# A gated delta-rule recurrence regrouped: 64 tokens by sixteen heads per item instead of 128 tokens by eight

## The diff under test

An item becomes 64 tokens (`TC = 64`) by all sixteen heads (`QN = 8` pairs), again 16 items. A head's scores are 64x64 instead of 128x128, two heads share the partitions of a score tile, and the inverse ends with the 64-block: the joining to 128 (`pT64`, `pX64`, and copies and additions around it) is gone. The right side AK·V + A·S is summed in one accumulator and copied once. There is one state for all heads, handed on from each item to the next. The factors per feature (k_k, k_a, r_k), which were ScalarE's scale and bias, VectorE's scalar operand or folded into TensorE's weights, are multiplied in by GpSimd (`kr`, `ta`, `t`, `rr`). Loads and stores of an item are 1024 rows of 64 tokens instead of 512 rows of 128. The blocks of N on the diagonal are copied from the N kept in SBUF instead of from PSUM. The order of steps within an iteration is changed on VectorE and ScalarE.

```diff
-        NG = 2
-        GP = RH // 2 // NG
-        GH = 2 * GP
-        ITEMS = NT * NG
+        TC = DH
+        ITEMS = TP // TC
+        QN = RH // 2
+        SN = QN // 2
+        GH = 2 * SN
...
-        BG = Order(sem("sc_pool"), "kp:s rk:s b:s rkm:i sum:o o:o R:s", AHEAD, -3, ITEMS + 1, ITEMS)
+        BG = Order(sem("sc_pool"), "kr:s ta:s t:s kp:s rk:s rr:s b:s rkm:i sum:o o:o R:s", AHEAD, -3, ITEMS + 1, ITEMS)
...
-                    pool.wait_ge(BA.sem, BA.of("t", s))
+                    pool.wait_ge(in_a[s % 2], 64 * (s // 2 + 1) + START)
+                    if s:
+                        pool.wait_ge(BV.sem, BV.of("kkn", s - 1))
+                        pool.wait_ge(BA.sem, BA.of("sq", s - 1))
+                    tt(f_kr[:, :, :], f_in["k"][:, s % 2, :, :], per_feature("rwkv_k_k"), ALU.mult).then_inc(BG.sem, BG.turn("kr", s))
...
+                    tt(f_t[:, :, :], f_in["a"][:, s % 2, :, :], per_feature("rwkv_k_a"), ALU.mult).then_inc(BG.sem, BG.turn("ta", s))
...
+                    tt(f_t[:, :, :], f_t[:, :, :], per_token(c_oka[:, 0:QN]), ALU.add).then_inc(BG.sem, BG.turn("t", s))
...
+                    tt(f_rk[:, :, :], f_rk[:, :, :], per_feature("rwkv_r_k"), ALU.mult).then_inc(BG.sem, BG.turn("rr", s))
...
-            def scores(b, left, right):
-                for q in range(GP):
-                    for e in range(2):
-                        ins = mm(PS[:, b + e, P * q:P * q + P], left[half(e), q, :], right[half(e), q, :], start=True, stop=True)
+            def scores(first, left, right):
+                for j in range(SN):
+                    for b in range(2):
+                        for e in range(2):
+                            ins = mm(PS[half(b), e, at_slot(j, first)], left[half(e), 2 * j + b, :], right[half(e), 2 * j + b, :], start=True, stop=True)
                 return ins
...
-                    for h in range(GH):
-                        ins = mm(PS[half(1), 2, DH * h:DH * h + DH], g_N[half(0), n % 2, h, DH:P], i_Xa[half(0), h, :], start=True, stop=True)
-                    ins.then_inc(BP.sem, BP.turn("pT64", n))
...
+                    for j in range(SN):
+                        for e in range(2):
+                            for b in range(2):
+                                ins = mm(PS[half(b), 6 + e, at_slot(j, SN * TC)], g_AK[half(b), n % 2, SN * e + j, :], turned(t_V, n % 3, b, e, j),
+                                         start=(j == 0), stop=False, skip_group_check=True)
+                    ins.then_inc(BP.sem, BP.turn("pAV", n))
...
-                    for e in range(2):
-                        for q in range(GP):
-                            h = GP * e + q
-                            ins = mm(PS[:, 6, DH * h:DH * h + DH], i_XT[:, h, :], q_rhs[:, e, q, :], start=True, stop=True)
+                    for h in range(GH):
+                        for b in range(2):
+                            ins = mm(PS[half(b), 6, at_slot(h)], i_XT[half(b), h, :], q_rhs[half(b), h, :], start=True, stop=True)
                     ins.then_inc(BP.sem, BP.turn("pU", n))
...
-                    for q in range(GP):
-                        ins = stt(f_kk[:, q, :], f_in["k"][:, s % 2, q, :], vec("rwkv_k_k", GP * (s % NG) + q), f_ns[:, q, :], ALU.mult, ALU.mult)
-                    ins.then_inc(BV.sem, BV.turn("kkn", s))
+                    tt(f_kk[:, :, :], f_kr[:, :, :], f_ns[:, :, :], ALU.mult).then_inc(BV.sem, BV.turn("kkn", s))
```

More of the change, by code:

```diff
@@ L2843, in decoder_step @@
[L2843 to L2847, removed]
+        i_XT = room("i_XT", [P, GH, TC])
+        arenas["regions"][0] = base["h"]
+        q_rhs, q_u = room("q_rhs", [P, GH, DH]), room("q_u", [P, GH, DH])
@@ L2871, in decoder_step @@
         QV = Steps(sem("e_dve"), [f"{x}.{v}" for v in range(VP) for x in "ta sa sw sb s1 vk s2 tr y".split()] + "mu1 mu2 yc yw yb ye yg yt".split())
-        s_kept = [buf[half(0), :, :, :].rearrange("v e q k -> v (e q k)") for buf in (q_rhs, q_u)]
+        s_kept = [buf[half(0), :, :].rearrange("v h k -> v (h k)") for buf in (q_rhs, q_u)]
         d_bd = {m: nc.alloc_sbuf_tensor_at(f"d_bd{m}", [P, P], F32, offset=free_at["v"] + 2048 + 512 * i) for i, m in enumerate((2, 4, 8, 16))}
@@ L2889, in decoder_step, with score_banks, per_token, per_feature @@
         GM = Steps(sem("b_masks"), [f"bd{m}{x}" for m in (2, 4, 8, 16, 32, 64) for x in "ab"] + ["strict"] + [f"{x}{m}" for m in (1, 2, 4, 8, 16) for x in ("lev", "up")]
-                   + "incl cen kk2 wkk ones reset wrk XT Xa S".split())
+                   + "incl cen s64a s64b i64a i64b ones reset XT S".split())
         VM = Steps(sem("b_ic_done"), "i0 l0 l1 l2 l3 l4 cen oka".split())
         quad = lambda i: slice(32 * i, 32 * i + 32)
-        item = lambda n: (n // NG, n % NG)
         wide = lambda ap: ap.rearrange("p q t -> p (q t)")
[L2896 to L2901, removed]
+        bank = lambda b: PS[:, b, :].rearrange("p (q t) -> p q t", q=QN)
+        by_head = lambda ap: ap.rearrange("p (e s) t -> p e s t", e=2)
+        by_slot = lambda ap: ap.rearrange("p (s b) t -> p b s t", b=2)
+        LOW, HIGH = slice(0, SN * TC), slice(SN * TC, 2 * SN * TC)
+        def score_banks(cols):
+            return PS[:, 0:2, cols].rearrange("p e (s t) -> p e s t", t=TC)
+        def per_token(ap):
+            return ap.rearrange("p (q o) -> p q o", o=1).broadcast_to([P, QN, TC])
+        def per_feature(name):
+            return per_token(vecs[:, VEC[name]:VEC[name] + QN])
         def per_col(name):
@@ L2907, in every, with every_head @@
             return mask[:, :].rearrange("p (o t) -> p o t", o=1).broadcast_to([P, n, mask.shape[1]])
+        def every_head(mask):
+            return mask[:, :].rearrange("p (e s t) -> p e s t", e=1, s=1).broadcast_to([P, 2, SN, TC])
         def state_rows(state, j):
@@ L2975, in scan_sync @@
                                      s_kept[g].rearrange("v (h k) -> v h k", k=DH)).then_inc(SC["s_out"], 16)
-                if 0 <= o < ITEMS - NG:
-                    c, g = item(o)
+                if 0 <= o < ITEMS - 2:
                     sp.wait_ge(BG.sem, BG.of("o", o))
-                    sp.dma_start(tile(mix2[W4 * g:W4 * g + W4, P * c:P * c + P]), q_o[o % 2][:, :, :]).then_inc(out_st[o % 2], 16)
-            sp.wait_ge(SC["s_out"], 16 * NG + START)
+                    sp.dma_start(tile(mix2[:, TC * o:TC * o + TC]), q_o[o % 2][:, :, :]).then_inc(out_st[o % 2], 16)
+            sp.wait_ge(SC["s_out"], 16 * SG + START)
             sp.wait_ge(e_out, 16 * 4 + START)
@@ L3004, in levels_gpsimd @@
             GM.chain(pool, nc.gpsimd.tensor_scalar(m_cen[:, :], m_bd64[:, :], -1.0 / DH, None, ALU.mult), "cen")
-            kk = vecs[:, VEC["rwkv_k_k"]:VEC["rwkv_k_k"] + 2 * GP]
-            GM.chain(pool, tt(c_kk2[:, :], kk, kk, ALU.mult), "kk2")
-            GM.chain(pool, tt(w_kk[:, :, :], every(m_bd64, 2 * GP), c_kk2[:, :].rearrange("p (k o) -> p k o", o=1).broadcast_to([P, 2 * GP, P]), ALU.mult), "wkk")
+            for name, dst, src in (("s64", m_s64, m_strict), ("i64", m_i64, m_incl)):
+                for b, x in enumerate("ab"):
+                    GM.chain(pool, nc.gpsimd.tensor_copy(dst[half(b), :], src[half(b), half(b)]), name + x)
             GM.chain(pool, pool.memset(m_reset[:, :, :], 1.0), "ones")
@@ L3045, in scan_gpsimd @@
             pool.sem_inc(SC["region"], 1)
[L3046 to L3049, removed]
+            GM.chain(pool, pool.memset(i_XT[:, :, :], 0.0), "XT")
+            GM.chain(pool, pool.memset(q_S[:, 0, :, :], 0.0), "S")
             for k in range(-3, ITEMS + 1):
@@ L3071, in scan_gpsimd @@
                     pool.wait_ge(BA.sem, BA.of("rkc", i))
-                    tt(g_RK[:, i % 2, :, :], g_RK[:, i % 2, :, :], every(m_incl, GH), ALU.mult).then_inc(BG.sem, BG.turn("rkm", i))
+                    tt(g_RK[:, i % 2, :, :], g_RK[:, i % 2, :, :], every(m_i64, GH), ALU.mult).then_inc(BG.sem, BG.turn("rkm", i))
                 if o == ITEMS - 1:
                     pool.wait_ge(QV.sem, QV["yt"] + START)
-                    pool.wait_ge(BG.sem, BG.of("o", ITEMS - NG))
+                    pool.wait_ge(BG.sem, BG.of("o", ITEMS - 2))
                     split_w(pool, 0, plan["out1"][0], KT, sum(plan["out1"]) + 1)
@@ L3125, in level_X, with turned @@
                     for r in range(4):
-                        ins = mm(PS[quad(r), 3, 32 * h:32 * h + 32], i_X[quad(r), j % 2, 1, h, :], i_T[quad(r), h, :], start=True, stop=True)
+                        ins = mm(PS[quad(r), 2, 32 * (GH + h):32 * (GH + h) + 32], i_X[quad(r), j % 2, 1, h, :], i_T[quad(r), h, :], start=True, stop=True)
                 return ins
-            part = lambda h, a, b: PS[half(b), 6 + a, DH * h:DH * h + DH]
-            state = lambda j: q_S[:, j % NG, (j // NG) % 2, :, :]
-            nothing = m_incl[half(1), 0:DH]
+            def turned(buf, i, b, e, j):
+                return buf[half(b), i, P * j + DH * e:P * j + DH * e + DH]
+            state = lambda j: q_S[:, j % 2, :, :]
```

(123 more changed lines are left out.)

304 lines of the change are left out of this document (110 added, 194 removed).

## The program it belongs to

```python
kk = heads((k * k_k).astype(f32))
kk = kk / jnp.maximum(jnp.sqrt(jnp.sum(kk * kk, axis=-1, keepdims=True)), 1e-12)
k = k.astype(f32) * (1.0 + (a - 1.0) * k_a.astype(f32))
y, s_new = wkv7_scan(rh, heads(decay), kh, vh, -kk, kk * ah, s0)
# wkv7_scan, for each token:
#   S = S * w + (S @ a)[..., None] * b + v[..., None] * k ;  y = S @ r
mu = jnp.mean(y, axis=-1, keepdims=True)
var = jnp.mean(jnp.square(y - mu), axis=-1, keepdims=True)
y = ((y - mu) * lax.rsqrt(var + GN_EPS)).reshape(B, T, D) * ln_w + ln_b
bonus = jnp.sum(rh * kh * r_k, axis=-1, keepdims=True) * vh
y = (y + bonus.reshape(B, T, D)) * g
```

## Baseline

| | |
|---|---|
| median of three runs | 3156.05 us |
| profiled execution, its span | 3145.1 us |
| PE / PEld busy | 2974.7 us (95%) / 2792.1 us (89%) |
| DVE / ACT / POOL busy | 1597.1 (51%) / 959.8 (31%) / 1335.8 us (42%) |
| recurrence, about 1793 to 2290 us of the span | 16 items, one every 27.3 to 29.4 us once the pipeline is full |
| granted clock in the recurrence | 0.71, then 0.83 in its first 94 us, 1.00 after that |

### One profiled run, no edit

How to read it: one execution, slowest core, us unless ns; L and a number is a source line. 1 busy time by engine, 2 the same in 40 slices (tenths; PEclk the granted TensorE clock), 3 DMA queues, 4 the chain that set the end, 5 groups by cost and what they waited for, 6 DMA issues and landing times.

```text
span 3145.1 us, 73222 instructions
## 1 busy us (share of the span) xinstructions
PE 2974.7 (95%) x32144; PEld 2792.1 (89%) x32144; DVE 1597.1 (51%) x2130; ACT 959.8 (31%) x1668; POOL 1335.8 (42%) x1016
## 2 busy tenths in 40 slices
PE   7999988899999999999999889999889999999997
PEld 6988955889999999988999877878788999999997
DVE  4232255358666651256322156788625876664125
ACT  5132165342111121024211157666534211111112
POOL 2322310336777743351423223333233677774331
PEclk9999999999999999999999989999999999999999
DMA  3344354322333243203422313222152222324311
GB/s 111 112 131 123 120 165 150 103 91 71 81 82 115 82 135 142 55 27 152 156 90 92 106 47 101 69 61 74 45 177 81 81 77 73 109 80 142 142 39 69
DMA packets 341418, 311.19 MB, mean 99 GB/s; under 512 B 35304, under 2 KB 302004, under 8 KB 339965
## 3 DMA queue, kind: packets, MB, share of 16 engines
q1 hardware_dynamic: 324650, 274.91, 29.1%
q10 hardware_dynamic: 16466, 31.83, 2.7%
HBM read 212.24 MB, written 94.06 MB: 97 GB/s over the span
## 4 chain that ended last, share of the span: by engine, by line
PE 83%; DVE 9%; issue 3%; ACT 3%; DMA 2%; SPq 0%; ACTq 0%; POOL 0%; DVEq 0%
PE PS L727 26%; PE PS L888 25%; PE PS L1791 7%; PE PS L569 3%; PE PS L3114 2%; PE PS L3120 1%; PE PS L2608 1%; PE PS L3126 1%; PE PS L3108 1%; PE PS L3104 1%; PE PS L3234 1%; PE PS L2106 1%; DVE act_lo L2801 1%; PE PS L3100 1%; PE PS L2114 1%
## 5 line engine op out<-in xcount | busy, mean ns | idle before, releaser
L727 PE MATMUL PS<-act_hi,w_hi 128*128 128x344 f32 x1800 | 577.8, 321 | 24.9 <-DVE act_lo L3039 10.8
L706 POOL CAST w_hi<-w_raw 128x1024 fp32r<-128x1024 f32 (+1 forms) x118 | 131.0, 1110 | 1059.8 <-issue 461.5
L727 PE MATMUL PS<-act_lo,w_hi 128*128 128x344 f32 x1800 | 575.1, 319 | 0.0
L727 PE MATMUL PS<-act_hi,w_lo 128*128 128x344 f32 x1800 | 574.7, 319 | 0.0
L888 PE MATMUL PS<-T,wq_S 128*128 128x258 f32 x2880 | 365.9, 283 | 0.0
L888 PE MATMUL PS<-act_hi,wq_A 128*128 128x258 f32 x1920 | 364.5, 282 | 0.0
L727 PEld LDWEIGHTS PS<-act_hi,w_hi 128*128 128x128 f32 x1800 | 339.1, 188 | 28.6 <-issue 19.9
L888 PEld LDWEIGHTS PS<-T,wq_S 128*128 128x128 f32 x2880 | 354.7, 189 | 0.0
L727 PEld LDWEIGHTS PS<-act_hi,w_lo 128*128 128x128 f32 x1800 | 339.1, 188 | 0.0
L727 PEld LDWEIGHTS PS<-act_lo,w_hi 128*128 128x128 f32 x1800 | 339.0, 188 | 0.0
L888 PEld LDWEIGHTS PS<-act_hi,wq_A 128*128 128x128 f32 x1920 | 305.5, 190 | 0.0
(11 more groups left out here) (651 smaller groups left out, 6169.8 us busy)
## 6 DMA issues: line engine op xcount, KB each, us to landing
hidd<-hid_out SPq DMA_DIRECT2D x44, 516.0 KB, 3.3
w_raw<-in_ffn_w_gate_dram SPq DMA_DIRECT2D x44, 512.0 KB, 4.8
w_raw<-in_ffn_w_up_dram SPq DMA_DIRECT2D x44, 512.0 KB, 6.1
w_raw<-in_ffn_w_down_dram SPq DMA_DIRECT2D x32, 512.0 KB, 4.2
hid_in<-hidd SPq DMA_DIRECT2D x28, 516.0 KB, 7.0
proj<-stage ACTq DMA_DIRECT2D x24, 516.0 KB, 2.7
xT<-xkeep SPq DMA_DIRECT2D x3, 4128.0 KB, 12.4
rw<-z_st SPq DMA_DIRECT2D x24, 516.0 KB, 2.9
```

The source lines that it names most:

```text
L706: nc.gpsimd.tensor_copy(w_hi[:, u, 0:kts, :], w_raw[:, u, 0:kts, :]).then_inc(w_hi_done, 1)
L727: mm = nc.tensor.matmul(PS[:, 3 * u + c, 0:CH], w[:, u, kt, :], x[:, kt, CH * c:CH * c + CH], start=(kt == 0 and part == 0), stop=(kt == k ...
```

## Expected

TensorE's queue was taken to set the recurrence's period; with TensorE at 22 us, VectorE near 23 and exposed handovers, items of about 28.3 us become 24.7, 3.6 x 16 = 58 us off: 3098 us, 8 in 10 between 3074 and 3130.

## On the chip

New time over old: 1.0246, so slower.

The kernel after takes 3231.11 us (median of four runs, 3226.76 to 3234.75) where the kernel before, run beside it, takes 3154.83: ratio 1.0246, 95% interval 1.0225 to 1.0266. The change makes it slower by about 76 us. In the two profiled executions, 87.6 us apart, the first item's u is copied at 1857.1 us before and 1855.7 after, the last item's at 2277.1 and 2359.2: the loss lies in the recurrence. The period of an item, from the second copy of u on VectorE to the fifteenth, thirteen items on, went from 28.33 to 34.74 us.

What follows compares the result with a forecast made beforehand.

Steps and rivals of the forecast that it cites:

- TensorE's work: Layer 2's recurrence, per item: TensorE's busy time falls by some 5 us, from 26.9 at full clock to 22.
- score groups and quadrant products: TensorE, per item: four score groups from 1.09 to 0.6 us each, 2.0 saved; right-side inverse 1.93 to 1.2, saving 0.7.
- The busy times of the others in a late item: Late recurrence items: VectorE from 25.0 to about 23 us, ScalarE 19.8 to about 17, GpSimd 11.1 to about 15.
- With TensorE at 22 and VectorE near 23 ... I take 24.7 us per item: Late recurrence items: with handovers no long matmul group hides, the period is 24.7 us; 3.6 x 16 = 58 us off.
- The handover between items in the state: State now passes from every item to the next: about 6 us, said to fit; VectorE gains about 0.6 us in it.
- GpSimd as the loop that would make it slower: Loop kk product, square, norm, kk, b, A and B, scores, gate: at a 30 us period, 3183 us; slower overall 0.08.
- Twice the packets: Loads of 64 tokens need twice the packets; listed as counting against the gain, no size given.
- At full clock: Late item before the change: TensorE busy 26.9 of 28.4 us at full clock, so its queue sets the period.

## Review

### Why the prediction was wrong

The prediction was 3098 us (3074 to 3130) with 0.87 for faster; the kernel takes 3231. The main cause is that TensorE, full before, now waits in every item for steps of VectorE and ScalarE: 6.2 us of waits for other engines per item against 0.5 before.

- **TensorE's work: right.** A fall of some 5 us per item, to 22, was forecast from the durations of score groups and quadrant products. Busy time times granted clock fell from 26.8 to 21.6 us. The busy times of the others in a late item were near the forecast too: VectorE 24.25 us (23), ScalarE 16.8 (17), GpSimd 14.0 (15).
- **"With TensorE at 22 and VectorE near 23 ... I take 24.7 us per item": this step failed.** It put the period at TensorE's 22 us plus 2.7 for all handovers, less than 2 above VectorE's busy time. The item takes 34.7 us: 21.6 of TensorE's work, 4.1 by which the lower clock stretches it, 6.2 of waits for other engines and 2.8 of gaps in which nothing that the profile shows is waited for. No engine is busy more than three quarters of the time. Once TensorE isn't full, the period is the length of a ring of handovers, and the forecast didn't add it up: norm operations and copies on ScalarE (about 4 us), the end of the item on TensorE, state, i_C, scan, mask and bonus product on VectorE (about 9 us, and the samples' pieces between them), the middle of the item on TensorE, then levels, u and normalisation on VectorE. Before, TensorE was busy through these stretches and idle for 1.5 us per item; after, it is idle for 9.0.
- **The main cause of the measured loss is this ring, with steps in fixed places on it.** Moving three ScalarE copies ahead of the eight norm operations, and VectorE's scan ahead of its wait for the last level, with no work changed, brought the ratio from 1.0246 to 1.0143, the period from 34.7 to 32.8 us and the waits for other engines from 6.2 to 4.0. Replacing the eight operations of 64 columns (2.76 us) by one (0.81 us), with the first feature tile's scale and bias for all, alone brought 1.0175, though ScalarE is busy half the time only. So two fifths of the loss are shown by the moved steps; that the rest lies on the same ring is read from TensorE's waits and was not removed by any run. Both places are partly the change's own: it had moved the scan behind the state, and it made eight norm operations of four (1.65 us before).
- **The handover between items in the state, called harmless (about 6 us): its own part wasn't isolated.** None of TensorE's waits in ten items ends with the state. But the state's two operations stand ahead of the bonus product, for which TensorE does wait, and they take 2.07 us (0.69 + 1.38) where they took 0.82 (two of 0.41): 1.25 more, where 0.6 was forecast.
- **GpSimd as the loop that would make it slower, period 30 us: not that loop, and a minor part.** Without its four new operations the ratio was still 1.0185. It acts by slowing VectorE: i_C took 2.55 us beside it and 1.48 without it, the state's product 1.38 and 0.69. The Trainium skill, GPSIMD Engine Reference, Specifications, says that its SBUF access is shared with VectorE and contends with instructions of two SBUF inputs; these two are such, and the trace agrees.
- **Twice the packets: harmless, as forecast.** The loads of a late item took 3.2 to 5.1 us to land against 2.9 to 5.6 before, and TensorE waited for none of them.
- **"At full clock": failed as a consequence.** With TensorE idle a quarter of the time, the mean granted clock fell from 1.00 to 0.84, a mixture of its two levels, 2.4 and 1.2 GHz, and busy time per item stayed near 26 us. By this reckoning 4.1 of the 10.0 us between the item forecast and the item measured are the clock's. Filler matmuls in the idle time brought it to 0.95 and left the ratio at 1.0231, but they also brought more gaps (27.3 to 48.5 us in 350), so what the clock alone is worth stays open.
- **The number of instructions wasn't in the sum at all.** The change has less arithmetic in more instructions, 980 matmul records per item against 900. With the instructions of the level products halved and their columns kept (every second head then gets its neighbour's weights), the kernel after went from 1.0246 to 1.0091 and the kernel before from 1 to 0.9871. As both gain, it is a limit of either kernel and hardly a cause of the loss, but the forecast ran into it: with 7.7 instruction blocks per item, the closest of them 3.3 us apart, an item would take 7.7 x 3.3 = 25.4 us, an estimate above the 24.7 forecast.

### What to carry to other kernels

When the fullest engine loses work, the next period isn't the busy time of the second fullest: follow one item's handovers through all engines, add them up, and see which of them the fullest engine had covered with its own work. Steps that others wait for belong ahead of steps that only end an item, also on an engine that is half idle. When products are cut into smaller ones, count instructions as well as columns: here the blocks of 128 matmul records with their weight loads came at least 3.3 us apart, 26 ns for each record, and a level product uses them up at 11 ns each (64 records in 0.68 us).

### What the runs showed of the hardware

- TensorE's instructions come in blocks of 16 KB (256 instructions, 128 matmul records with their weight loads). In the full pipeline two blocks begin at least 3.3 us apart in all eleven traces (3.6 to 6.2 in eight of ten cases in the kernel after; in the filling pipeline two traces have one pair 3.2 us apart). Where small matmuls use them up faster, TensorE stops, for up to 2.7 us, and the profile shows no releaser; in the kernel after these stops end 2.2 to 2.8 us behind the start of a block. A level group of 64 records passes in 0.68 us, so two such groups in a row use up a block in 1.4 us.
- The Trainium skill, Runtime: NRT & Kernel Launch, Instruction fetch mechanics, gives the same blocks of 16 KiB and calls the cost of crossing one mostly hidden. Here it isn't hidden: the stops take 1.0 us per item before, 2.8 after, 3.3 with the steps moved.
- GpSimd's own operations lengthen too where they run beside VectorE's: f_kp, a product of two tiles of 128x512, took 1.60 us in the kernel after, where it runs beside i_C, and 1.27 before.
